# RWKV-7 levels: a level's first products ahead of the filler's, not in turns with them

### What is the reference?

```python
def step(S, inp):
    rt, wt, kt, vt, kkt, at = inp
    sa = jnp.einsum('rbhvk,rbhk->rbhv', S, -kkt)
    S = S * wt[..., None, :] + sa[..., None] * (kkt * at)[..., None, :] + vt[..., None] * kt[..., None, :]
    return S, jnp.einsum('rbhvk,rbhk->rbhv', S, rt)
```

### What does the change do?

In levels 1 to 4 the 12 products of `lt_run` were issued in turns with those of the filler: one product of the level, one of the filler, and so on until the shorter list was used up. Now all 12 products of the level are issued first, and then all of the filler's. The filler's wait still stands ahead of both.

```diff
@@ -2170,7 +2170,8 @@
                 for d in range(2):
                     done(pe, "grown", n, 2 * i - 1 + d)
                     beside = filler(pe, n, 1 - par, 3 * i - 3 + d, a)
-                    alternate(lt_run(d, i), beside)
+                    alternate(lt_run(d, i))
+                    alternate(beside)
                 for d in range(2):
                     tz_pe(pe, n, d, i)
                     if d == 0:
```

### What did one profiled run look like?

How to read it: one execution, slowest core, us unless ns; L and a number is a source line. 1 busy time by engine, 2 the same in 40 slices (tenths; PEclk the granted TensorE clock), 3 DMA queues, 4 the chain that set the end, 5 groups by cost and what they waited for, 6 DMA issues and landing times. The chain is left out here.

```text
span 2054.7 us, 49121 instructions
## 1 busy us (share of the span) xinstructions
PE 1862.2 (91%) x20798; PEld 1739.0 (85%) x20798; DVE 955.9 (47%) x1619; ACT 608.2 (30%) x1339; POOL 773.7 (38%) x622
## 2 busy tenths in 40 slices
PE   6599799997997788888875999999999999999998
PEld 3588799887997677777763999999999999999998
DVE  7702843668334454444537465343434242424264
ACT  4413144322115445555532143020202020101034
POOL 3502331434752322234534513434343434343460
PEclk7699899998999799999997999999999999999999
DMA  9655110112110000000001301111111111111112
GB/s 298 202 178 182 31 33 22 29 36 79 33 40 22 3 8 5 4 4 4 4 26 41 115 21 32 51 31 51 31 51 31 51 36 46 36 47 40 52 52 93
DMA packets 148182, 110.33 MB, mean 54 GB/s; under 512 B 13298, under 2 KB 144393, under 8 KB 147757
## 3 DMA queue, kind: packets, MB, share of 16 engines
q1 hardware_dynamic: 148013, 107.83, 17.2%
HBM read 93.17 MB, written 14.55 MB: 52 GB/s over the span
## 5 line engine op out<-in xcount | busy, mean ns | idle before, releaser
L253 PE MATMUL banks<-Z_r 128*128 128x384 f32 x2016 | 350.8, 334 | 0.0
L253 PEld LDWEIGHTS banks<-Z_r 128*128 128x128 f32 x2016 | 349.5, 188 | 0.3
L2732 DVE SCALAR_TENSOR_TENSOR XT<-banks,MOD,XT 128x128 f32 x224 | 110.8, 516 | 226.0 <-PE banks L253 225.2
L3066 ACT ACTIVATE PAD<-banks 128x384 f32<-128x384 f32 x96 | 47.2, 492 | 504.1 <-PE banks L2961 503.8
L235 POOL TENSOR_TENSOR Z_r<-Z,ones 128x512 fp32r<-128x512 f32 x56 | 77.0, 1376 | 254.3 <-DMA Z<-in_mlp_w 254.3
L235 POOL TENSOR_TENSOR W_r<-Z,ones 128x1024 fp32r<-128x1024 f32 x32 | 77.1, 2409 | 240.6 <-DMA Z<-in_mlp_w 240.6
L3182 DVE TENSOR_TENSOR PAD<-PAD 128x384 f32<-128x384 f32 x96 | 98.5, 1026 | 143.0 <-ACT PAD L3066 142.8
L2961 PE MATMUL banks<-HT_r,W_r 128*128 128x384 f32 x768 | 149.1, 335 | 2.4 <-ACT HT_r L3033 1.6
L2961 PE MATMUL banks<-YT_r,W_r 128*128 128x384 f32 x768 | 148.6, 334 | 0.0
L2961 PE MATMUL banks<-HT_r,Z_r 128*128 128x384 f32 x768 | 148.5, 334 | 0.0
L2961 PEld LDWEIGHTS banks<-HT_r,W_r 128*128 128x128 f32 x768 | 134.5, 188 | 3.3 <-issue 1.9
(11 more groups left out here) (415 smaller groups left out, 3959.6 us busy)
## 6 DMA issues: line engine op xcount, KB each, us to landing
Z<-in_w_mod SPq DMA_DIRECT2D x16, 1024.0 KB, 5.2
Z<-in_mlp_w SPq DMA_DIRECT2D x32, 512.0 KB, 4.2
Z<-in_mlp_w SPq DMA_DIRECT2D x58, 256.0 KB, 2.7
YT<-in_w_in SPq DMA_DIRECT2D x18, 512.0 KB, 3.9
XT<-in_w_mod SPq DMA_DIRECT2D x8, 1024.0 KB, 9.0
residual<-Z SPq DMA_DIRECT2D x1, 4608.0 KB, 18.6
low_part<-XT_r SPq DMA_DIRECT2D x1, 4608.0 KB, 15.8
XT<-low_part SPq DMA_DIRECT2D x8, 576.0 KB, 5.7
```

The source lines that it names most:

```text
L253: mm = nc.tensor.matmul(self.bank(slot, g), w[slot][:, k, :], x(k, g), start=(n == 0 and k == 0), stop=(n == 2 and k == self.blocks - 1))
L2732: ins = nc.vector.scalar_tensor_tensor(out=x, in0=S.PS[3 * slot + g][:, a:b], scalar=S.MOD[:, ds(col, 1), c:c + 1].rearrange("p a b -> p ( ...
L3066: nc.scalar.activation(R[slot][:, grp(g)], up.bank(slot, g), ACT.Relu).then_inc(up.drained[g].sem, 1)
```

### What were the times without the change?

| what | us |
|---|---|
| median of 3 runs | 2063.51 |
| lowest and highest run | 2054.66, 2063.88 |
| the profiled execution's own time | 2056.42 |
| its span | 2054.7 |
| RWKV-7 rounds, from 678 to about 1071 us of the span | 393 |
| PE busy in those 393 us | 324.46 |
| DVE busy in them | 180.83 |
| ACT busy in them | 203.25 |
| POOL busy in them | 131.18 |

### What was predicted before the run?

TensorE's queue sets the pace in the RWKV-7 rounds. Level 1's -1.3 us, about 0 for levels 2 and 3 and -0.35 for level 4 made 1.6 us a round, 14 us over nine rounds: 2050 us, range 2038 to 2062.

### What happened to the run time?

The edit saved 1.3% of the run time.

The kernel after takes 2031.53 us (median of 4 runs, 2029.07 to 2033.0) against 2060.07 us before (4 runs, 2054.66 to 2063.88): ratio 0.9867, 95% interval 0.9841 to 0.9892. The profiled executions span 2028.3 and 2054.7 us, a difference of 26.4 us.

A forecast was written before the change was run, and what follows sets the result against it.

The forecast's parts named there:

- Which filler pays: Fillers beside a level's products: turns are free with 64x64 work, dear with three 128x128 transposes (1.28 us against 0.55 alone).
- Why the products' being ahead helps: At transpose places: without turns the level's products end about 1.3 us sooner and TensorE saves about 0.7 us.
- Level 1: First level of a round: direction 1's mask, its scan and filler k = 2 come 1.3 us sooner; k = 0's separation costs nothing.
- Levels 2 to 4: Levels 2 and 3 have one place of each kind, +0.6 and -0.7, about 0; level 4 about -0.35 us.
- The transposes' term: Transpose places in levels 2 to 4: TensorE saves about 0.7 us at each when they are put apart.
- the other term: 64-row fillers put apart: TensorE issues 0.6 us more per place, 0.35 us for the short one in level 4.
- The other way: Level 1's saved wait only moves to the next, three 64-row places cost 1.6 us a round: about 2076 us; slower given 0.06.

### Why was the prediction wrong?

**The cause.** The kernel became 28.5 us faster because whole-array transposes (128x128, three to a place) no longer stand in turns with the 64x64 products of a level. With this alone the kernel took 2024.38 us against 2058.72 before (ratio 0.9834). With only the other fillers, products of 64 token rows, put apart it took 2059.77 us (ratio 1.001). In turns each step between a 64x64 product and a 128x128 transpose took about 0.26 us from start to start, while the products alone start every 0.06 us (12 in 0.70 us). With 64x64 products in turns in the place of the transposes, the same place took 0.71 us and the mask behind it started 0.97 us after the first product, where it had been 2.37. The Trainium skill, page "TensorEngine Tiling (Array Packing)", section "Key Properties", says that changing the tiling mode, and not just the tile, drains TensorE. This case's trace agrees in that every step between the two sizes costs about 0.26 us; it does not show what the time goes into.

**Which filler pays.** The prediction said that turns are free beside 64x64 work and dear beside transposes. That held, and it gave the right direction.

**Why the products' being ahead helps.** It said that the level's products would end 1.3 us sooner, and the mask behind them with it. The mask did come sooner (2.37 to 0.96 us after the first product in level 3 of one round). But the order was not what mattered most: with the three transposes in one block ahead of the products the kernel took 2024.21 us, as fast as with them behind (2024.38). The price was the crossings' time on TensorE, which is the engine that sets the pace.

**Level 1.** Forecast were 1.3 us a round, all of it by a wait: the mask comes sooner, and the filler in the middle of the level (k = 2), for which TensorE had waited 1.78 us, with it. With level 1 alone changed the kernel took 2044.35 us, 14.4 us less than before, 1.6 us a round (1.2 at equal clock, an estimate). The size was nearly right, the way to it only in part. The 1.78 us were the longest of these waits; their mean was 1.1 us (9.1 us in 8) and fell to 0.7 (5.3 us in 8). And with the transposes in a block ahead of the products this wait stayed at 1.1 us, and the kernel was still as fast. The larger part is time that TensorE no longer spends on crossings.

**Levels 2 to 4: the step that failed.** The sum gave them 0.35 us a round: "+0.6 and -0.7, about 0" for levels 2 and 3, and 0.35 for level 4. They gave 12.8 us, 1.4 us a round. The transposes' term held there: forecast were three places at 0.7 us, 2.1 us a round; putting the transposes apart in all levels gave 34.3 us and level 1 alone 14.4, which leaves 19.9 us, 2.2 us a round. It is the other term, what the 64-row fillers cost when put apart, that was too large: 0.6 + 0.6 + 0.35 = 1.55 us a round forecast, and about 0.8 measured (7.2 us between the full change and the transposes alone, over nine rounds; by other comparisons 0.6 to 1.0). Calling two differences of 0.1 us "about 0" lost 0.2 us more. Together that is 0.95 us a round, 8 to 9 of the 14 us that the forecast lacked.

**The clock, which the sum left out.** TensorE's granted clock was at its lower level (1.2 GHz) for 34.1 and 17.1 us of the rounds in two traces of before, and for none in the trace after. The runs' own clocks and the rounds at the upper level put the change's work at about 21 us and leave 6 to 8 us to the clock (an estimate, from 0.001 of mean clock going with 1.3 us). Without this part the kernel would have come to about 2039 us, just within the forecast range.

**Why the 64-row fillers were cheap.** There are two reasons, and the trace of before showed the first. In level 3 a 64-row filler of 12 products (k = 6) follows direction 0's products, and then TensorE waits for ScalarE's copy for direction 1: 0.81 us before, 0.37 us after. From 680 to 1030 us such waits for ScalarE's copy took 7.9 us (11 of them) with only the transposes apart and 3.8 us (9) in the kernel after. The filler's extra time fell partly into a wait, as the prediction had seen only for the filler of level 1's direction 0. The second is an overlap, in the timeline of the kernel after, in level 3 (XT is the level's product, YT,misc filler k = 6):

```profile
819.91 0.70 PE L2001 MATMUL banks<-XT 64*64 64x64 f32 x18
...
820.40 0.27 PE L2001 MATMUL banks<-YT,misc 64*64 64x64 f32 x2
...
820.57 0.74 PE L2001 MATMUL banks<-YT,misc 64*64 64x64 f32 x19
```

The filler's rows begin at 820.40 us, before the level's products are through, and the last starts at 820.57 + 0.74 - 0.22 = 821.09 us. Both lists took 1.18 us, not the 1.4 us of the forecast, which laid them end to end.

**The other way.** The feared case was that the wait saved in level 1 only moves, and the 64-row places cost 1.6 us a round, for 2076 us. It left out what the same prediction gives the transposes of levels 2 to 4, 2.1 us a round; with them it would have come out faster too. What was feared of the wait did not happen either: the wait of the filler k = 2 became shorter, and from 680 to 1030 us no wait of TensorE for another engine grew by over 0.3 us, but for one of 1.7 us ahead of the rounds. Only the pauses in which it waits for nothing that the profile shows went from 10.3 and 12.9 us in the two traces of before to 15.2 us.

**What stays open.** Why the kernel before spends more time at the lower clock is not settled. The kernel with only the 64-row fillers apart has all transposes in turns, and its trace had no such stretch in the rounds; the one with 64x64 products in their place had 13.7 us.

### What carries over to other kernels?

Group TensorE's instructions by the size of the array tile they use: here a filler of another tile size belonged in one block, ahead or behind, and not in turns. Turns are worth having between 64x64 products that use different quarters of the array (here the level's products write to the other half of the partitions than the one they read, the fillers to the same): 24 such products took 0.8 us in turns, and 1.18 us one list after the other. The best version here does both (2024.38 us), and it is about 7 us faster than the change. When medians are 1% apart, compare the granted clocks too: with the 64-row fillers apart the median showed no cost, and rounds at the same clock showed 0.9 us each. When costing work that moves, ask for each place what stands behind it: time put ahead of a wait is free up to that wait's length.

### What did the runs show of the hardware?

- Between a 64x64 product and a 128x128 transpose TensorE took 0.25 to 0.27 us from start to start in either direction, at the upper clock; three transposes in a row start 0.11 us apart (0.55 us for three, the last 0.33 us long).
- Two lists of 64x64 products issued one behind the other overlap at the seam, by about 0.2 us: 24 products start within 1.18 us, and 12 alone within 0.70 us. The Trainium skill, "TensorEngine Tiling (Array Packing)", "Key Properties", says that different tiles can load and multiply in parallel. The trace agrees, with 24 products in 0.8 us in turns against 12 in 0.70 us alone.
- Replacing 12 transposes a round by 48 small products went with longer pauses of TensorE without a visible cause: 10.3 us (14 times) and 12.9 us (17 times) in two traces without, 37.3 us (49 times) with them, between 680 and 1030 us.
- Within one kernel, executions with 0.001 less of mean granted clock took 1.3 us more (an estimate over 52 executions, 2012 to 2070 us long).
